# Nine landing places for weight chunks in place of seven, in a latent-attention and MLP layer

### What does this kernel compute?

```python
h = x @ w_in                                   # 2048 -> 512 (cq) + 512 (ckv) + 64 (k_rope)
cq, ckv, k_rope = rms_norm(cq), rms_norm(ckv), rope(k_rope)
q  = (cq @ w_uq)                               # 16 heads, 128 + 64 with rope
kv = (ckv @ w_ukv)                             # 16 heads, 128 (keys) + 128 (values)
o  = causal_softmax_attention(q, k, v)
h  = layer_norm(ALPHA * x + o @ w_o)           # 2048 x 2048
out = layer_norm(ALPHA * h + square(relu(h @ w_up)) @ w_down)   # 2048 x 8192, 8192 x 2048
```

### What was edited?

`SLOTS` goes from 7 to 9, so `raw` has nine places of 8 KB per partition. The arena grows by 15,840 bytes per partition, and the program is built with 256 bytes per partition for descriptors of software DMA in place of the default. `take_turns` now deals out nine places and the same twelve spares.

```diff
-SLOTS = 7
+SLOTS = 9
...
-        ARENA = 53200 * 4
+        ARENA = 57160 * 4
...
-    nc = _bacc.Bacc("TRN2", target_bir_lowering=False, num_devices=1)
+    nc = _bacc.Bacc("TRN2", target_bir_lowering=False, num_devices=1, dynamic_dma_scratch_size=256)
```

### What does the profiler show before the change?

The page is one execution under the profiler, slowest core; times in us unless marked ns, Lnnn a source line. Parts: engine busy times, 40 slices in busy tenths (PEclk is TensorE's granted clock), DMA queues, the critical chain, the costliest instruction groups (busy, mean ns, idle before and its releaser), DMA issues.

```text
span 606.8 us, 6427 instructions; the slowest of 8 cores (601.7 to 606.8 us)
## 1 busy us (share of the span) xinstructions
PE 503.9 (83%) x2344; PEld 369.2 (61%) x2344; DVE 479.1 (79%) x576; ACT 429.2 (71%) x569; POOL 0.4 (0%) x5
## 2 busy tenths in 40 slices
PE   5999799889899938888888888888999877777773
PEld 5999686679886625655655655656566544445441
DVE  4775667666579977888888888989699877778786
ACT  4654789945498867787787787788698666657672
POOL 0000000000000000000000000000000000000000
PEclk9999979989899977999999999999899999998997
DMA  8999929430979999999999999999999999999970
GB/s 240 324 316 338 336 73 300 153 136 1 331 228 317 340 331 343 339 346 335 342 325 340 343 340 344 340 329 331 343 343 344 343 338 332 343 331 343 341 281 35
DMA packets 28550, 180.18 MB, mean 297 GB/s; under 512 B 3172, under 2 KB 3172, under 8 KB 7912
## 3 DMA queue, kind: packets, MB, share of 16 engines
q1 hardware_dynamic: 28520, 179.78, 88.3%
HBM read 179.25 MB, written 0.52 MB: 296 GB/s over the span
## 4 chain that ended last, share of the span: by engine, by line
PE 35%; DVE 25%; DMA 22%; ACT 14%; issue 4%; SPq 0%; ACTq 0%; DVEq 0%
DVE parts L649 20%; DMA spare<-w_down 15%; PE bank L973 9%; PE bank L958 8%; ACT parts L353 8%; PE bank L959 6%; DMA raw<-w_down 6%; PE bank L1196 2%; PE bank L949 1%; PE bank L951 1%; PE bank L950 1%; ACT rows L454 1%; DVE hid_t L912 1%; DVE small L858 1%; DVE z L856 1%
## 5 line engine op out<-in xcount | busy, mean ns | idle before, releaser
L649 DVE TENSOR_TENSOR parts<-raw,parts 128x1024 fp32r<-128x1024 f32 (+1 forms) x193 | 221.5, 1189 | 59.1 <-ACT parts L353 58.9
L353 ACT ACTIVATE parts<-raw 128x1024 fp32r<-128x1024 f32 (+1 forms) x193 | 190.2, 1027 | 55.6 <-DMA raw<-w_down 25.3
L649 DVE TENSOR_TENSOR parts<-spare,parts 128x1024 fp32r<-128x1024 f32 x130 | 152.9, 1220 | 20.7 <-ACT parts L353 20.5
L353 ACT ACTIVATE parts<-spare 128x1024 fp32r<-128x1024 f32 x130 | 130.5, 1050 | 23.4 <-DMA spare<-w_down 15.9
L958 PE MATMUL bank<-parts,hid_t 128*128 128x512 f32 x256 | 114.3, 447 | 30.7 <-DVE parts L649 30.2
L958 PE MATMUL bank<-parts,h_t 128*128 128x512 f32 x256 | 113.2, 442 | 27.8 <-DVE parts L649 24.9
L959 PE MATMUL bank<-parts,hid_t 128*128 128x512 f32 x256 | 102.4, 400 | 0.0
L959 PE MATMUL bank<-parts,h_t 128*128 128x512 f32 x256 | 102.3, 400 | 0.0
L958 PEld LDWEIGHTS bank<-parts,hid_t 128*128 128x128 f32 x256 | 48.7, 190 | 81.4 <-DVE parts L649 67.7
L958 PEld LDWEIGHTS bank<-parts,h_t 128*128 128x128 f32 x256 | 48.9, 191 | 71.5 <-DVE parts L649 55.3
L959 PEld LDWEIGHTS bank<-parts,h_t 128*128 128x128 f32 x256 | 49.2, 192 | 7.0
(11 more groups left out here) (170 smaller groups left out, 576.7 us busy)
## 6 DMA issues: line engine op xcount, KB each, us to landing
raw<-w_down SPq DMA_DIRECT2D x37, 1024.0 KB, 30.2
raw<-w_up SPq DMA_DIRECT2D x33, 1024.0 KB, 16.9
spare<-w_up SPq DMA_DIRECT2D x31, 1024.0 KB, 17.4
spare<-w_down SPq DMA_DIRECT2D x26, 1024.0 KB, 28.6
raw<-w_o SPq DMA_DIRECT2D x9, 1024.0 KB, 6.0
spare<-w_o SPq DMA_DIRECT2D x7, 1024.0 KB, 10.8
raw<-w_uq SPq DMA_DIRECT2D x6, 1024.0 KB, 16.1
raw<-w_kv SPq DMA_DIRECT2D x16, 288.0 KB, 10.7
```

The source lines that it names most:

```text
L353: act.activation(hi(u)[:, 0:n_cols], raw_of(n)[:, UNIT * (u % 2):UNIT * (u % 2) + n_cols], ACT.Copy)\
L649: dve.tensor_tensor(lo(u)[:, 0:n_cols], raw_of(n)[:, UNIT * (u % 2):UNIT * (u % 2) + n_cols], hi(u)[:, 0:n_cols].bitcast(f32), ALU.subtrac ...
```

### What were the times without the change?

| | |
|---|---|
| time, median of 3 runs | 607.33 us (607.29 to 607.57) |
| profiled execution: span of its slowest core | 606.8 us |
| spans of all cores | 601.7 to 606.8 us |
| PE / PEld / DVE / ACT busy | 83% / 61% / 79% / 71% |
| moved by DMA | 180.18 MB, mean 297 GB/s |
| hardware DMA queue of the chunks | 28520 packets, 179.78 MB, 88.3% of 16 engines |
| chain that ended last | PE 35%, DVE 25%, DMA 22%, ACT 14%, issue 4% |

### Did it help?

Run time went down by 0.96%.

With nine places the kernel takes 601.72 us (median of 4 runs, 600.79 to 602.59) against 607.45 us (4 runs, 607.29 to 608.06). The ratio is 0.9904 with a 95% interval of 0.9889 to 0.9919: 5.7 us less, between 4.9 and 6.7.

What follows compares the result with a forecast made beforehand. The prediction took the weight stream to set the end, with two chunks landing in its earlier pause: 607.3 - 6.2 = 601.1 us. It forecast 601.2 us, range 599.8 to 604.0 us.

Steps and rivals of the forecast that it cites:

- The end is set by the weight stream: From 454 to 590 us transfers of w_down set the end, which moves only if fewer bytes are left once saturated.
- Two places put two chunks into the pause: Between 75 and 180 us, where the queue waits for places, two more places take two more chunks of 1.05 MB.
- The size, 2 x 3.1 = 6.2 us: At the kernel's end: two chunks ahead, about 3.1 us of transfer each, make it 6.2 us faster.
- Compute can use the head start: In w_down splits take 2.3 us a chunk against 3.1 for a transfer, reaching the stream near 475 us; whole gain stands.
- The way to the other side: A late borrowed area comes before ready places, the in-order queue loses two chunks more than won: near 613 us; slower 0.05.

### Why was the prediction right, and where it fell short?

The main cause is that two more chunks of weights land between 75 and 180 us, where attention cannot use them yet and the stream used to stand still for want of places. From there on the stream is saturated to the end and sets the end, so the kernel ends earlier by about the transfer time of two chunks. With the two places given out only through that pause and the layer norm behind it the kernel took 602.17 us; with the two given out only after the pause it took 607.26 us, against 607.4 before.

- **The end is set by the weight stream.** It was read from the chain that ended last, which is transfers of w_down from 454 to 590 us, and it held. All engines did the same work (TensorE 503.9 us busy before, 503.1 after), and the kernel still became 5.7 us faster. In the mean over all cores the last wait for a transfer is over at 580.9 us instead of 587.3.
- **Two places put two chunks into the pause.** It held: by 180 us the cores had moved 44.2 MB in the mean instead of 42.0, two chunks of 1.05 MB more, and 1.94 MB of it came behind 75 us. With one more place in place of two the kernel took 604.04 us, 3.3 us less than before, about one transfer.
- **The size, 2 x 3.1 = 6.2 us, held within the noise.** Measured are 5.7 us, between 4.9 and 6.7, and the last wait for a transfer is over 6.4 us earlier in the mean over all cores. The half microsecond between forecast and median is no sign of a smaller head start: the traces put it at 1.9 to 2.1 chunks.
- **Compute can use the head start.** The splits, which use up a chunk and set its place free, were reckoned at 2.3 us a chunk against 3.1 for a transfer, to run into the stream some 8 chunks later, near 475 us. It held: the chain that ended last passes from the splits to the transfers at 478 us in the mean over the eight cores (471.6 to 481.6), where before it did so at 454.0 to 458.5 us on six cores (the other two, near 489, had the lowest granted clock, 0.92). The slowest core alone, 481.6 against 454.0, would make the catching up look longer than it is. Some 100 us of saturated stream were left.
- **What the prediction overlooked.** It counted the two chunks as won once the stream restarts for good, as if one pause were all. There is a second stretch in which the stream needs the places. The layer norm stops the splits from about 218 to 231 us, so no place comes free: no core issues a transfer for some 19 us, from 217.5 to 236.5 us in the mean, and the stream lives on what has been issued. At 236 us 3.5 transfers were still outstanding with nine places, in the mean over the cores. With the two extra places withdrawn before the norm it was 1.1, the DMA share fell to 0.81 to 0.91 on all cores from 225 to 240 us, and the kernel took 603.36 us in place of 601.72 (the intervals of the two overlap; the traces show the gap). The change keeps its places, so the sum was not hurt. That is luck, as the prediction did not ask for it.
- **The rest of the change is not the cause.** With the larger arena, the moved tiles and the small descriptor memory but seven places the kernel took 606.67 us, 0.9981 of before with an interval from 0.9966 to 0.9997. A few tenths of a per cent at most are open there.
- **The way to the other side did not come about.** A borrowed area that holds up the queue in order was the fear; the same waits follow each other at the same times, only two chunks further on: the third chunk of w_o is now issued at 100.3 us in the mean over all cores, as the first was before.

The Trainium skill, Perfetto Trace Analysis, Optimization Strategy, advises to take the engine that bounds the kernel, to find its gaps and to ask what blocks it there. This case agrees: the DMA's gap, a share of 0.22 from 75 to 90 us, was blocked by places, and filling it by 2 MB was worth 5.7 us, while places added where the share was 1.00 were worth nothing (607.26 us).

### What carries over to other kernels?

When a stream of loads sets the end, a landing place is worth the transfer time of what it holds, once, and only if the stream pauses for want of places somewhere ahead of its saturated part: here 2 x 1 MB at 340 GB/s, and 5.7 us measured. Look for every stretch in which the consumer stops (here attention and a layer norm), since the places must last through all of them; where the DMA share was 1.00, more places only lengthened the queue (17 to 22 us from issue to landing). And read such a sum over all cores, because one core's trace can lie up to 2 us off for reasons that have nothing to do with the change.

### What did the runs show of the hardware?

The rate of the saturated stream did not follow the number of transfers outstanding. From 260 to 380 us, in the mean over all cores, it was 335 GB/s in the kernel whose two extra places end with the layer norm, 341 in the one whose two end before it, 339 in the kernel before and 336 in the one whose two come only after the pause, at shares of 0.99 to 1.00. The median time from issue to landing of the w_up chunks was 12, 14, 17 and 22 us in these four, on the slowest core of each: about four to seven transfers of 3.1 us. The Trainium skill, DMA: Bandwidth & Descriptors, section Bandwidth, states that with both cores of a memory domain streaming each gets about 358 GB/s; these rates, with all eight cores streaming, lie 5 to 6% below it.

The arena that holds the tiles of the changed kernel takes 57160 x 4 = 228,640 bytes, or 223.3 KiB, of each partition. The Trainium skill, SBUF — State Buffer, section "SBUF size: 192, 224, or 256?", counts about 208 KiB as usable because 16 KiB hold the descriptors of software DMA. Here the measurement goes further: the weight stream is listed under the hardware queue, and with 256 bytes set aside for the descriptors of software DMA the kernel ran with its 223.3 KiB, at the 601.72 us above.
